# Triangular inverses of a chunked delta-rule mixer on 32x32 diagonal blocks, joined by two levels on off-diagonal blocks

**Profile.** How to read it: one execution, slowest core, us unless ns; L and a number is a source line. 1 busy time by engine, 2 the same in 40 slices (tenths; PEclk the granted TensorE clock), 3 DMA queues, 4 the chain that set the end, 5 groups by cost and what they waited for, 6 DMA issues and landing times.

```text
span 1723.1 us, 22014 instructions
## 1 busy us (share of the span) xinstructions
PE 1597.1 (93%) x8306; PEld 1335.9 (78%) x8306; DVE 1296.4 (75%) x1077; ACT 944.5 (55%) x730; POOL 174.6 (10%) x125
## 2 busy tenths in 40 slices
PE   6988997999797576999999999999999999999996
PEld 6968957999776444788788788788788888887885
DVE  4695436954346945788888888898888888898887
ACT  4431124343311212576777777777777777777775
POOL 0026208900012311000000000000000000000000
PEclk9978998999988787899999999999999999999998
DMA  9200016565602115599999999999999999999993
GB/s 349 99 13 1 1 49 238 166 203 186 195 13 80 43 54 203 172 377 338 341 376 338 342 368 337 349 365 343 339 373 336 345 374 326 355 374 324 358 367 121
DMA packets 189343, 427.74 MB, mean 248 GB/s; under 512 B 6897, under 2 KB 49009, under 8 KB 174962
## 3 DMA queue, kind: packets, MB, share of 16 engines
q1 hardware_dynamic: 188434, 424.44, 68.9%
q0 software_dynamic: 576, 2.10, 0.4%
q10 hardware_dynamic: 288, 0.59, 0.1%
HBM read 426.05 MB, written 1.05 MB: 248 GB/s over the span
## 4 chain that ended last, share of the span: by engine, by line
PE 85%; DVE 8%; issue 3%; ACT 2%; POOL 1%; DMA 0%; DVEq 0%; ACTq 0%; SPq 0%; POOLq 0%
PE ps L1813 36%; PE ps L1805 16%; PE ps L1075 7%; PE ps L1269 3%; PE ps L432 3%; PE ps L1063 3%; PE ps L522 3%; PE ps L1776 2%; PE ps L1783 2%; PE ps L1790 2%; PE ps L612 1%; PE ps L628 1%; PE ps L626 1%; ACT split L1689 1%; DVE split L1036 1%
## 5 line engine op out<-in xcount | busy, mean ns | idle before, releaser
L1695 DVE TENSOR_TENSOR split<-ring,split 128x2048 fp32r<-128x2048 f32 x339 | 775.9, 2291 | 142.3 <-ACT split L1689 141.5
L1689 ACT ACTIVATE split<-ring 128x2048 fp32r<-128x2048 f32 x339 | 649.7, 1919 | 268.5 <-PE ps L1813 169.5
L1813 PE MATMUL ps<-split,xg_parts 128*128 128x512 f32 x2688 | 645.3, 396 | 4.5 <-DVE xg_parts L1969 4.5
L1813 PEld LDWEIGHTS ps<-split,xg_parts 128*128 128x128 f32 x2688 | 502.6, 189 | 117.3 <-issue 15.3
L1805 PE MATMUL ps<-split,ht_parts 128*128 128x512 f32 x1344 | 316.5, 391 | 0.0
L1805 PEld LDWEIGHTS ps<-split,ht_parts 128*128 128x128 f32 x1344 | 250.6, 188 | 51.2
L1036 DVE TENSOR_TENSOR split<-ring,split 128x2048 fp32r<-128x2048 f32 x33 | 95.7, 2903 | 64.5 <-ACT split L1031 64.5
L1075 PE MATMUL ps<-xn_parts,split 128*128 128x256 f32 x1056 | 131.4, 287 | 4.5 <-DVE xn_parts L412 3.9
L1075 PEld LDWEIGHTS ps<-xn_parts,split 128*128 128x128 f32 x1056 | 130.5, 195 | 5.9 <-DVE xn_parts L412 4.1
L1031 ACT ACTIVATE split<-ring 128x2048 fp32r<-128x2048 f32 x33 | 63.2, 1915 | 117.8 <-PE ps L1075 79.8
L1063 PE MATMUL ps<-split,act_parts 128*128 128x512 f32 x264 | 61.8, 390 | 0.3 <-DVE split L1036 0.3
(11 more groups left out here) (362 smaller groups left out, 1478.7 us busy)
## 6 DMA issues: line engine op xcount, KB each, us to landing
ring<-l_moe_w_gate_dram SPq DMA_DIRECT2D x114, 1024.0 KB, 5.2
ring<-l_moe_w_up_dram SPq DMA_DIRECT2D x113, 1024.0 KB, 5.5
ring<-l_moe_w_down_dram SPq DMA_DIRECT2D x112, 1024.0 KB, 5.3
ring<-l_w_in_dram SPq DMA_DIRECT2D x19, 1024.0 KB, 8.3
ring<-l_ffn_w_gate_dram SPq DMA_DIRECT2D x11, 1024.0 KB, 5.2
ring<-l_ffn_w_up_dram SPq DMA_DIRECT2D x11, 1024.0 KB, 5.2
ring<-l_ffn_w_down_dram SPq DMA_DIRECT2D x11, 1024.0 KB, 4.9
ring<-l_w_out_dram SPq DMA_DIRECT2D x4, 2048.0 KB, 12.0
```

The lines of the kernel that those rows point to most:

```text
L1689: act.activation(split[:, n % 3, 0, :], raw, ACT.Copy).then_inc(hi_ready, 1)
L1695: dve.tensor_tensor(split[:, n % 3, 1, :], raw, split[:, n % 3, 0, :].bitcast(F32), ALU.subtract).then_inc(lo_ready, 1)
L1813: last = pe.matmul(ps[:, 2 + 2 * (u % 2) + (kind == "up"), :], xg_parts[:, a, 4 * half + j, :], w[:, b, j, :], start=half == j == a == b == 0,
```

**Old kernel.**

| | us |
|---|---|
| median of 3 | 1726.01 |
| lowest, highest | 1721.92, 1726.09 |
| the profiled execution's own time (span of its trace) | 1723.1 |
| TensorE busy | 1597.1 (93% of the span) |
| TensorE weight load busy | 1335.9 (78%) |
| VectorE busy | 1296.4 (75%) |
| ScalarE busy | 944.5 (55%) |
| GpSimd busy | 174.6 (10%) |

**Computes.**

```python
def rwkv7_step(state, inp):
    r_t, w_t, k_t, v_t, a_t, b_t = inp
    sa = jnp.einsum('bhvk,bhk->bhv', state, a_t)
    state = (state * w_t[:, :, None, :] + sa[..., None] * b_t[:, :, None, :]
             + v_t[..., None] * k_t[:, :, None, :])
    return state, jnp.einsum('bhvk,bhk->bhv', state, r_t)

def even_layer(x, ...):
    p = rms_norm(x, norm_pre_mix) @ w_in
    ya = rwkv7_mix(p[..., :A_IN], *rwkv_p)
    yb = gmlp_mix(p[..., A_IN:], *gmlp_p)
    y = jnp.concatenate([ya, yb], axis=-1) @ w_out
    x = x + rms_norm(y, norm_post_mix)
    x = x + rms_norm(swiglu(rms_norm(x, norm_pre_ffn), *ffn_p), norm_post_ffn)
    return x
```

**Patch.**

- Five levels (blocks of 1 to 16) are done on the four 32x32 diagonal blocks of each matrix alone: a matmul takes 32 rows of the contraction, 32 columns of weights and 32 moving columns. The inverse's transpose is no longer computed on TensorE but is turned by VectorE in 32x32 blocks. The first of the five is a masked copy on VectorE, with no matmul.
- Two more levels join pairs of blocks, 32 to 64 and 64 to 128, by matmuls on the off-diagonal blocks alone, and the pieces are placed in `inv_full`.
- Only the first of the four matrices is built ahead of the inversion, in four wide masked copies. The other three are built in eight steps (`more_mats`), two ahead of the levels and six between the levels' matmuls.
- The products with b and k read their head's 64 rows straight from `bt` and `kt`; the copies in `bk_head` are gone. The masking of all four levels' matrices is done ahead by GpSimd.
- The gMLP bias is added by one 512-column matmul per chunk in place of four of 128.
- `mats` moves to slots 0 and 1 of the ring, the output weights to slots 2 and 3 with a later load; four FFN loads, not two, are issued ahead of the output projection's end.
- Semaphores are merged; the numbers they carry change accordingly elsewhere.

```diff
+BLK = 32
+SMALL = 5
...
-        mats = ring_flat[:, 2 * SLOT:4 * SLOT].rearrange("p (m j n) -> p m j n", m=NH * NC, j=4)
+        mats = ring_flat[:, 0:2 * SLOT].rearrange("p (m j n) -> p m j n", m=NH * NC, j=4)
...
             for c in range(NC):
+                pe.matmul(ps[:, 4 + c, :], const("one")[0:1, :], bs_row[0:1, :], start=True, stop=False)
                 for g in range(WT):
-                    o = ps[:, 4 + c, g * P:(g + 1) * P]
-                    pe.matmul(o, v_rows[:, c, g * P:(g + 1) * P], ws_t[:, g, :], start=True, stop=False)
-                    last = pe.matmul(o, const("one")[0:1, :], bs_row[0:1, g * P:(g + 1) * P],
-                                     start=False, stop=True)
+                    last = pe.matmul(ps[:, 4 + c, g * P:(g + 1) * P], v_rows[:, c, g * P:(g + 1) * P], ws_t[:, g, :],
+                                     start=False, stop=g == WT - 1)
                 last.then_inc(gs_done, 1)
 
             pe.wait_ge(ab_ready, 1)
-            pe.wait_ge(ga_ready, 1)
+            pe.wait_ge(gates_ready, 2)
+            for g in range(2):
+                for i in (2 * g, 2 * g + 1):
+                    for c in range(NC):
+                        for n in range(2):
+                            lo = slice(n * HD, (n + 1) * HD)
+                            at = (2 * (i % 2) + c) * P
+                            last = pe.matmul(ps[:, 2 * g + n, at:at + P], bt[lo, i, c * P:(c + 1) * P],
+                                             ar[lo, i, c, 0, :], start=True, stop=True)
+                last.then_inc(mat_done, 1)
             for n, src in enumerate((bt, kt)):
                 for i in range(WT):
-                    last = pe.transpose(ps[:, 2 + n, i * P:(i + 1) * P], src[:, i, 0:P], ident)
+                    last = pe.transpose(ps[:, 6 + n, i * P:(i + 1) * P], src[:, i, 0:P], ident)
                 last.then_inc(rows_done, 1)
-            pe.wait_ge(b_head, 2)
-            pe.wait_ge(k_head, 2)
...
+            def more_mats(k):
+
+                i, c = divmod(k, NC)
...
                 for n in range(2):
+                    lo = slice(n * HD, (n + 1) * HD)
+                    pe.matmul(ps[:, 4 + 2 * (k % 2) + n, 0:P], bt[lo, i, c * P:(c + 1) * P],
+                              ar[lo, i, c, 1, :], start=True, stop=True)
+                for n in range(2):
+                    lo = slice(n * HD, (n + 1) * HD)
+                    last = pe.matmul(ps[:, 4 + 2 * (k % 2) + n, P:3 * P], kt[lo, i, c * P:(c + 1) * P],
+                                     ar[lo, i, c, :, :].rearrange("p a n -> p (a n)"), start=True, stop=True)
+                last.then_inc(mat_done, 1)
+            more_mats(0)
+            more_mats(1)
+
+            def blocks(g):
+                return range(8 * g, 8 * g + 8)
+            for lev in range(1, SMALL):
+                for g in range(2):
+                    pe.wait_ge(m_ready, lev)
+                    pe.wait_ge(z_turned, 2 * (lev - 1) + g + 1)
+                    for m in blocks(g):
+                        for q in range(4):
+                            r = slice(q * BLK, (q + 1) * BLK)
+                            last = pe.matmul(ps[r, g, (m % 8) * BLK:(m % 8 + 1) * BLK], level_m[r, lev - 1, m, :],
+                                             inv_z[r, m, :], start=True, stop=True)
+                    last.then_inc(w_done, 1)
+                if lev < 4:
+                    more_mats(2 * lev)
+                for g in range(2):
+                    pe.wait_ge(v_ready, 2 * (lev - 1) + g + 1)
+                    for m in blocks(g):
+                        for q in range(4):
+                            r = slice(q * BLK, (q + 1) * BLK)
+                            last = pe.matmul(ps[r, 2 + g, (m % 8) * BLK:(m % 8 + 1) * BLK], inv_v[r, m, :],
+                                             inv_t[r, m, :], start=True, stop=True)
+                    last.then_inc(t_done, 1)
+                if lev < 4:
+                    more_mats(2 * lev + 1)
+
+            def rows(b):
+                return slice(b * BLK, (b + 1) * BLK)
+            for g in range(2):
+                pe.wait_ge(z_turned, 2 * (SMALL - 1) + g + 1)
+                for m in blocks(g):
+                    for b in (0, 2):
+                        last = pe.matmul(ps[rows(b + 1), g, (m % 8) * BLK:(m % 8 + 1) * BLK],
+                                         mats[rows(b), m, 0, (b + 1) * BLK:(b + 2) * BLK], inv_z[rows(b), m, :],
+                                         start=True, stop=True)
+                last.then_inc(w_done, 1)
+            for g in range(2):
+                pe.wait_ge(v_ready, 2 * (SMALL - 1) + g + 1)
+                pe.wait_ge(t_copied, 2 * (SMALL - 1))
+                for m in blocks(g):
+                    cols = slice((m % 8) * BLK, (m % 8 + 1) * BLK)
+                    for b in (0, 2):
+                        pe.matmul(ps[rows(b), 2 + g, cols], inv_v[rows(b + 1), m, :], inv_t[rows(b + 1), m, :],
+                                  start=True, stop=True)
+                    last = pe.matmul(ps[rows(1), 4 + g, cols], inv_t[rows(1), m, :], inv_v[rows(1), m, :],
                                      start=True, stop=True)
-                last.then_inc(mat_done, 1)
-
-            pe.wait_ge(mat_ready, NH * NC)
-            for i in range(4 * LEVELS + 1):
-                if i < 4 * LEVELS:
-                    lev, q = divmod(i, 4)
-                    pe.wait_ge(m_ready, i + 1)
-                    if i >= 2:
-                        pe.wait_ge(v_ready, i - 1)
-                    if lev > 1:
-                        pe.wait_ge(t_copied, i - 7)
-                    elif lev == 1:
-                        pe.wait_ge(v_ready, i - 3)
-                    for j in range(4):
-                        o = ps[:, i % 2, j * P:(j + 1) * P]
-                        if lev == 0:
-                            last = pe.transpose(o, inv_m[:, q, j, :], ident)
-                        else:
-                            last = pe.matmul(o, inv_m[:, q, j, :], inv_t[:, q, j, :], start=True, stop=True)
-                    last.then_inc(u_done, 1)
-                n = i - 1
-                if n >= 4:
-                    lev, q = divmod(n, 4)
-                    pe.wait_ge(v_ready, n + 1)
-                    if lev > 1:
-                        pe.wait_ge(tt_copied, n - 7)
-                    b = 2 + 2 * (n % 3)
-                    if n >= 7:
-                        pe.wait_ge(tt_copied, n - 6)
-                        pe.wait_ge(t_copied, min(n - 6, 20))
-                    for j in range(4):
-                        if lev < LEVELS - 1:
-                            pe.matmul(ps[:, b, j * P:(j + 1) * P], inv_tt[:, q, j, :], inv_v[:, q, j, :],
-                                      start=True, stop=True)
-                        last = pe.matmul(ps[:, b + 1, j * P:(j + 1) * P], inv_v[:, q, j, :],
-                                         inv_tt[:, q, j, :], start=True, stop=True)
-                    last.then_inc(tt_done, 1)
-            pe.wait_ge(tt_copied, 24)
-
+                last.then_inc(t_done, 1)
+            lower, upper = slice(0, 2 * BLK), slice(2 * BLK, P)
+            for g in range(2):
+                pe.wait_ge(full_pool, 2)
+                pe.wait_ge(z_turned, 2 * SMALL + g + 1)
+                for m in blocks(g):
+                    last = pe.matmul(ps[upper, 6 + g, (m % 8) * HD:(m % 8 + 1) * HD], mats[lower, m, 0, HD:P],
+                                     inv_za[lower, m, :], start=True, stop=True)
+                last.then_inc(w_done, 1)
+            for g in range(2):
+                pe.wait_ge(full_act, 4)
+                pe.wait_ge(full_dve, 2)
+                if g == 0:
+                    pe.wait_ge(v_ready, 2 * SMALL + 1)
+                else:
+                    pe.wait_ge(full_act, 5)
+                for m in blocks(g):
+                    last = pe.matmul(ps[lower, g, (m % 8) * HD:(m % 8 + 1) * HD], inv_w[upper, m, :],
+                                     inv_full[upper, m, HD:P], start=True, stop=True)
+                last.then_inc(t_done, 1)
+            pe.wait_ge(full_dve, 3)
+            pe.wait_ge(full_act, 6)
...
-            act.wait_ge(ab_ready, 1)
-            act.wait_ge(bk_zero, 2)
+            def diagonal(g, q):
+                r, m = slice(q * BLK, (q + 1) * BLK), slice(8 * g, 8 * g + 8)
+                act.activation(diag_m[r, m, :], mats[r, m, 0, r], ACT.Copy).then_inc(diag_act, 1)
             for n in range(2):
-                lo = slice(n * HD, (n + 1) * HD)
-                act.activation(bk_head[lo, n, 0, :, :], bt[lo], ACT.Copy).then_inc(b_head, 1)
+                act.wait_ge(mat_ready, 2 * n + 2)
+                for q in (2, 3):
+                    diagonal(n, q)
             for n in range(2):
                 act.wait_ge(rows_done, 3 + n)
-                act.activation(bk_tok[:, n, :], ps[:, 2 + n, :], ACT.Copy).then_inc(rows_copied, 1)
-
```

(248 more changed lines are left out.)

89 lines of the change are left out of this document (36 added, 53 removed).

**Effect.** Change in run time: -2.2%.

The changed kernel took 1686.72 us (median of 4, 1685.95 to 1688.09) against 1726.05 us: a ratio of 0.9775 with a 95% interval of 0.9761 to 0.9789, so 39.3 us are gone. The forecast was 1697 us, 1678 to 1719.

A forecast was written before the change was run, and what follows sets the result against it. The inversion's own chain was taken to bound the changed stretch: a gain of 28 to 40 us, less a few for hand-overs, reaching the end nearly whole, from 1726.05 us to 1697 us, between 1678 and 1719.

The forecast's parts named there:

- the start of the levels: Front of the inversion: levels start once each pair's first matrix is built, masked and copied; about 12 us, to about 122.
- The joins: The two joining levels after the four small-block levels, a chain of short matmuls and copies: 12 us.
- the price of a small matmul's record: In the four levels: 29 ns a record if 32-column weights cost no more than 64-column ones; 256 records take 7.4 us.
- the 7 to 10 forecast: One small-block level: at most 10 us with about 2.6 us of interleaved matrix building, 7 to 8 if issue allows.
- 28 to 40 us: Time put on the four levels, and also the gain at the first right-hand sides, 162 to 174 us instead of 202.3.
- the allowance of 5: Taken off the chain's gain, as "a few" us, for hand-overs between four engines that no profile row shows.
- The strongest other side: Small waits keep the clock at 0.50, 58 ns a record, four levels 80 us, kernel near 1740 us; slower had chance 0.06.
- the moved loads: Loads moved by the change: they have time to land and change nothing.

**Why the gain came, and came larger than forecast.**

**Main cause.** TensorE's time on 128-wide tiles had set the pace of the inversion, and 32x32 blocks took it away. The chain from b and k being ready to the first right-hand side shrank from 92.1 us (110.2 to 202.3) to 54.8 us (109.6 to 164.4). With the old width put back in the four levels alone, all else as in the changed kernel, the kernel took 1707.0 us against 1686.7: 20.3 us of the 39.3. The order of the work is the smaller part: with the other three matrices all built ahead of the levels, not between them, it took 1691.6 us, 4.9 us more. The two figures overlap by some microseconds, since between wide matmuls the building costs its full time, about 2 us a level.

**The 37.9 us by which the first right-hand sides came earlier**, read one after the other from the traces, with the kernel that builds everything ahead as the step in between. The front (no copies by head, 64-row products, the first level a masked copy) gave 8.2 us: the first level with a matmul behind it began at 129.5 us, not 137.7. The four narrow levels gave 17.4 us: 26.5 against 43.9. The last two levels, now joins on off-diagonal blocks, gave 7.2 us: 13.5 against 20.8. Building between the levels gave the last 5.1 us. The width of the four levels and the order were varied; the front and the joins were only read from the traces.

**The step that held:** the start of the levels. It was put at about 122 us, by masked copies of twice the width, and was 122.35. The joins were put at 12 us and took 13.9 from their first matmul, 1.8 of it an idle gap behind that first record.

**The term that was mis-sized:** the price of a small matmul's record. It was taken at 29 ns, from 64-column weights with 64 moving columns, as an upper bound. The runs of 32x32x32 took 11 ns a record at full clock (93 in 1.02 us) and 15 ns at half (128 in 1.93 us). A level's 256 records are then 2.8 to 3.9 us and not 7.4. That four such tiles work side by side agrees with the Trainium skill, TensorEngine Tiling (Array Packing), section Tiling Modes, where different tiles load and multiply in parallel; the trace's 11 ns a record is less than half of the 29 ns of two 64-wide tiles in turn.

**What took its place:** the level did not fall to that. It took 7.0 us, the low end of the 7 to 10 forecast, but for another reason: gaps of 0.8 to 2.1 us in the middle of a run of matmuls, with no semaphore in them. A price more than twice too high and a wait that was not foreseen made up for each other, so that the range held for the levels is luck. With the same columns in half the instructions (the second matrix of each pair multiplied with the first one's block, so the inverses are not computed) the gaps vanished, a level took 3.9 us and the kernel 1673.6 us, 13.1 less. TensorE ran out of instructions: the gaps came about every 256 matmul and weight-load records (once after twice as many), 3.3 to 4.0 us apart, and the instructions arrived in 16 KB packets, one every 3.75 us, against 14.4 us before. The Trainium skill, Runtime: NRT & Kernel Launch, section Instruction fetch mechanics, gives such blocks of 16 KiB as 256 instructions, which would be two blocks for a level's 512 records, as the packets show. It also calls the cost of crossing a block mostly hidden; here it was not, by the gaps above, and the measurement decides.

**The sum:** with the start right and the levels at the lower end of 28 to 40 us, the first right-hand sides came at 164.4 us, inside the 162 to 174 forecast, a gain of 37.9 us. The central 1697 us stood for a gain of 29: the middle of 28 to 40, which is 34, less 5 us for hand-overs between engines. The chain came 4 us better than that middle, and the allowance of 5 was not wanted: with half the instructions all such hand-overs fit into 3.9 us a level. The two make 9 of the 10 us by which the forecast was too high. Two more terms stood in no sum and cancelled by luck: about 4 us lost right behind the inversion, and about 4 us gained much later, both below.

**The strongest other side** was that small waits would keep the clock at 0.50 and double the price of the small matmuls, to 80 us for four levels. The clock did fall: its mean of the four levels was 0.78, and 0.50 in the joins. But a record then cost 15 ns, not 58. The loss came behind the inversion, in wide matmuls that started at 1.2 GHz: 10.15 us for what had taken 6.20 us at 2.4 GHz.

**That the moved loads would change nothing** held: the output projection starts 34 us earlier, the FFN's first matmul too (239.9 against 273.9 us). About 4 us more were gained further on in unchanged code. 2.2 us of them lie in the second layer's input projection, whose first 5 us had a granted clock of 0.54 before and 1.00 in all four traces of the new kernel and its variants; why the clock differed there is not shown. The experts' stage took between 994.5 and 996.6 us in the five traces, without regard to the change; its 2 us are not explained.

**What to carry to other kernels.**

Ask of a blocked algorithm how many TensorE instructions it issues, not only how many columns: cutting 128-wide tiles to 32x32 blocks in four levels paid 17 to 20 us here, and then the number of instructions became the limit, worth another 13 us when the same columns came in half as many. That last figure prices the limit and is not yet a gain, as the kernel that gave it does not compute the inverses. Price a new stage by its parts, and do not take off an extra allowance for hand-overs that the other engines have room to hide. And look at the granted clock behind a stage of small matmuls: the wide ones that follow pay for it.

**What the hardware showed that was not expected.**

- A run of 32x32x32 fp32 matmuls, with the four diagonal tiles in turn, takes 11 ns a record at full clock; the same with 64 moving columns takes 17 ns (64 records in 1.10 us), so the second 32 columns cost half of the first. At half clock it was 15 ns (128 in 1.93 us) and 30 ns (64 in 1.93 us): there the same columns in half the instructions took the same time.
- TensorE stands idle inside an unbroken run of such matmuls, 0.8 to 2.1 us at a time, about once in 256 instructions, and is marked "issue" in the profile. Where it stood idle so, it went through 256 instructions in 3.7 us (seven times in the 25.8 us from 126.73 to 152.53). With half the instructions a level asked for 290 in 3.9 us, 256 in 3.4 us, and for the 15 us of the four levels no gap was seen; whether it would hold for longer is not shown.
- The granted clock moved with the gaps: in the levels it fell to 0.50 at times (mean 0.78), and where half the instructions left no gap it stood at 1.00 from 125 to 140 us. Through the joining levels it was 0.50, although TensorE is shown busy for 10.46 of 11.80 us there.
